# Rotation tables loaded once, stores on ScalarE's queue, x and query weights loaded at other times, in an encoder layer on eight cores

### What is the reference?

```python
h = rms_norm(x, norm1_g)                            # x (1, 8192, 2048) float32
qa, ka, va, qb, kb, vb = split(h @ w_in)            # 8 + 8 + 8 heads A; 8 query, 2 key, 2 value heads B; head_dim 128
out_a = dilated_window_attention(qa, ka, va)        # (window, dilation) = (128, 1), (512, 4), (2048, 16), ALiBi
qb_ = apply_rope(rms_norm(qb, q_norm_g), cos, sin)  # 2-D axial rotary positions
kb_ = apply_rope(rms_norm(kb, k_norm_g), cos, sin)
out_b = gqa_block_attention(qb_, kb_, vb)           # all 8192 keys
x = x + concat([out_a, out_b]) @ w_out
x = x + peer_ffn(rms_norm(x, norm2_g), ...)         # queries (2048 x 2048), top 16 of product keys, 16384 experts
out = rms_norm(x, final_g)
```

### What does the change do?

- The rotation tables lay in a 2 KB place that was loaded once for each of 24 groups, after the group before had used it. Those of the first stage are now loaded at once, 16 of 24 token tiles into the place of the last x chunk (index 11), which is loaded after the last query group has used them, and 8 into two places of their own. Those of the second set of jobs come in two loads (`rope3`, `rope4`).
- The stores of V, K, Q and the row norms of the first stage are issued by ScalarE, right behind the operation that makes them, and V is stored for each job. SyncE keeps the loads. The row norms come back in two parts instead of one.
- Of x only the first chunk is loaded beside the first two weight loads. After it, three chunks are under way at a time instead of four.
- The squares of a group move from GpSimd to VectorE. ScalarE takes the square roots ahead of the evictions.
- K, V and Q of the window are read back later. Mixer B takes the key tiles 24 to 63 first and then 0 to 23. V is laid out by head group, and half of the query weights are issued when mixer B's fourth head has ended, the other half after the eighth, as all were before; the order of the query blocks follows.
- The tiles of the output projection that the first head of mixer B takes in between start 8 tiles later.

```diff
             self.tA = at(R1, kb + 16, [128, 512])
-            self.rope = at(R1, kb + 18, [128, 4, 128])
             self.kr = at(R1, kb + 20, [128, 1024], BF16)
...
     post1, post3 = Post(64), Post(56)
+    ropeW = hwin[:, 11, :, :].bitcast(F32).rearrange("p a b -> p (a b)").rearrange("p (a b) -> p a b", a=16)
+    rope2 = [at(R1, 82, [128, 4, 128]), at(R1, 101.25, [128, 4, 128])]
+    rope3 = at(R1, 40, [128, 8, 128])
+    rope4 = at(R1, 80, [128, 32, 128])
+    iota = at(R1, 80, [128, 128])
...
     KT_B = at(H, 0, [128, 2, S], BF16)
-    V_B = at(H, 32, [128, 64, 260], BF16)
-    V_B4 = V_B.rearrange("p t (h c) -> p t h c", h=2)
+    V_B = at(H, 32, [128, 2, 64, 130], BF16)
+    V_B4 = V_B.rearrange("p h t c -> p t h c")
     Wkv3 = at(H, 64.5, [128, 16, 512], BF16)
...
             FILL_AT.setdefault(7 + 14 * i + int(1.5 * m), []).append((i, m))
-            FILL_AT0.setdefault(22 + 10 * i + m, []).append((i, m))
-    QRY = [(b, 0) for b in range(4)] + [(b, 1) for b in range(4)] + [(b, hf) for b in range(4, 16) for hf in range(2)]
+            FILL_AT0.setdefault(30 + 8 * i + m, []).append((i, m))
+    BLOCKS = [0, 1, 2, 3, 8, 9, 10, 11, 4, 5, 6, 7, 12, 13, 14, 15]
+    QRY = [(b, hf) for hf in range(2) for b in BLOCKS[0:4]] + [(b, hf) for b in BLOCKS[4:16] for hf in range(2)]
...
     SCHED = [item for _, item in sorted(timed, key=lambda z: z[0])]
+    KTILES = list(range(24, 64)) + list(range(24))
...
+    def rope_of(gi):
+        kind, num, t0, J = GROUPS[gi][0:4]
+        if t0 < 16:
+            return ropeW[:, t0:t0 + J, :], 0, "w"
+        if t0 < 24:
+            return rope2[t0 // 4 - 4], 1, "2"
+        if t0 < 32:
+            return rope3[:, t0 - 24:t0 - 20, :], 0, "3"
+        return rope4[:, t0 - 32:t0 - 28, :], 1, "4"
...
-        def rope_load(gi):
-            kind, num, t0, J, Hh, ml = GROUPS[gi]
-            if gi >= 1:
-                q.wait_ge(v_post, (gi - 1, "D"))
-            post = post1 if gi < NG1 else post3
-            e.dma_start(out=post.rope[:, 0:J, :], in_=ropeT[:, t0:t0 + J, :]).then_inc(d_rope.sem, d_rope.step(gi, 16))
         for i in range(4):
             staged(i)
+        e.dma_start(out=ropeW[:, 8:16, :], in_=ropeT[:, 8:16, :]).then_inc(d_rope[0].sem, d_rope[0].step("w", 16))
+        e.dma_start(out=ropeW[:, 0:8, :], in_=ropeT[:, 0:8, :]).then_inc(d_rope[0].sem, d_rope[0].step("w", 16))
+        q.wait_ge(v_ones, "iota")
+        for i in range(2):
+            e.dma_start(out=rope2[i], in_=ropeT[:, 16 + 4 * i:20 + 4 * i, :]).then_inc(d_rope[1].sem, d_rope[1].step("2", 16))
+        staged(4)
+        staged(5)
         q.wait_ge(v_fold, 1)
         e.dma_start(out=Wkvd, in_=Wkv1.rearrange("p a b -> p (a b)")).then_inc(d_wks.sem, d_wks.step("all", 16))
-        def spill(m):
-            for gi in groups_at(m, 0, 0, NJ1):
-                rope_load(gi)
-            if m in (2, 3):
-                staged(m + 2)
-            if 1 <= m <= NJ1 and JOBS[m - 1][0] == "kv":
-                ck = JOBS[m - 1][1]
-                q.wait_ge(v_rs, m - 1)
-                e.dma_start(out=rd[2 * ck:2 * ck + 2, :].rearrange("t p -> p t"),
-                            in_=rstdT[:, 2 * ck:2 * ck + 2]).then_inc(
-                    d_rd.sem, d_rd.step("all", 16))
-            for gi in groups_at(m, 1, 0, NJ1):
-                kind, C = GROUPS[gi][0:2]
-                if kind == "k":
-                    q.wait_ge(a_ev, m - 1)
-                    s = KORDER.index(C) % 2
-                    e.dma_start(out=Vd[C], in_=vst[s].rearrange("p a b -> p (a b)")).then_inc(d_vst[s].sem, d_vst[s].step(C, 16))
-            for gi in groups_at(m, 3, 0, NJ1):
-                kind, num = GROUPS[gi][0:2]
-                q.wait_ge(a_kT, gi)
-                src = kst[gi % 2]
-                if kind == "k":
-                    e.dma_start(out=Kd[num].rearrange("p h t -> p (h t)"), in_=src).then_inc(
-                        d_kst[gi % 2].sem, d_kst[gi % 2].step(gi, 16))
-                else:
-                    half, i = num
-                    e.dma_start(out=Qd[:, 4 * half:4 * half + 4, 256 * i:256 * i + 256],
-                                in_=src.rearrange("p (h t) -> p h t", h=4)).then_inc(d_kst[gi % 2].sem, d_kst[gi % 2].step(gi, 16))
...
-        for m in range(NJ1 + 3):
-            spill(m)
-            if m == 13:
-                q.wait_ge(v_fold, 5)
-                a_weight(0)
-                a_weight(1)
-            if m == NJ1:
-                q.wait_ge(d_rd, "all")
-                e.dma_start(out=rb, in_=rd.rearrange("t p -> (t p)").unsqueeze(0).to_broadcast([128, WIN])).then_inc(
-                    d_rb.sem, d_rb.step("all", 16))
+        def rows_load(part):
+            lo, hi = (0, 16) if part == 0 else (16, 24)
+            e.dma_start(out=rb[:, lo * 128:hi * 128],
+                        in_=rd[lo:hi, :].rearrange("t p -> (t p)").unsqueeze(0).to_broadcast([128, (hi - lo) * 128])).then_inc(
+                d_rb.sem, d_rb.step(part, 16))
+        q.wait_ge(v_fold, 5)
+        a_weight(0)
+        a_weight(1)
+        q.wait_ge(d_rd, 0)
+        rows_load(0)
+        q.wait_ge(d_rd, 1)
+        q.wait_ge(d_rb, 0)
+        rows_load(1)
         for wp in range(2, 6):
...
                 mask_load(h + 1)
-            if h == 7:
+            if h == 6:
                 q.wait_ge(p_prj, (7, 13, 3))
...
                 e.dma_start(out=Wkv3.rearrange("p a b -> p (a b)"), in_=Wkvd).then_inc(d_wkl.sem, d_wkl.step("all", 16))
-                for i in range(2):
-                    q.wait_ge(d_kst[i], NG1 - 2 + i)
-                    q.wait_ge(d_vst[i], KORDER[4 + i])
-                q.wait_ge(g_fold, 23)
-                for C in range(6):
-                    e.dma_start(out=KT_B[:, :, C * 512:(C + 1) * 512], in_=Kd[C]).then_inc(d_kl.sem, d_kl.step("all", 16))
-                    e.dma_start(out=V_B[:, 4 * C:4 * C + 4, :].rearrange("p a b -> p (a b)"), in_=Vd[C]).then_inc(
-                        d_vl.sem, d_vl.step("all", 16))
-                e.dma_start(out=QT_B, in_=Qd).then_inc(d_ql.sem, d_ql.step("all", 16))
+                q.wait_ge(v_prj, TURN["p", 7, 13])
+                e.dma_start(out=rope3, in_=ropeT[:, 24:32, :]).then_inc(d_rope[0].sem, d_rope[0].step("3", 16))
             q.wait_ge(v_prj, TURN["T", h])
             e.dma_start(out=Md[:, h, :], in_=mixS[h % 2]).then_inc(d_md[h % 2].sem, d_md[h % 2].step(h, 16))
+        for i in range(2):
+            q.wait_ge(d_kst[i], NG1 - 2 + i)
+        for i in range(3):
+            q.wait_ge(d_vst[i], 9 + i)
+        q.wait_ge(g_fold, 23)
         q.wait_ge(p_pv, 135)
-        for gi in range(NG1, len(GROUPS)):
-            rope_load(gi)
+        e.dma_start(out=rope4, in_=ropeT[:, 32:64, :]).then_inc(d_rope[1].sem, d_rope[1].step("4", 16))
+        e.dma_start(out=QT_B, in_=Qd).then_inc(d_ql.sem, d_ql.step("all", 16))
+        q.wait_ge(p_job, (NJ - 4, 1))
+        for C in range(6):
+            e.dma_start(out=KT_B[:, :, C * 512:(C + 1) * 512], in_=Kd[C]).then_inc(d_kl.sem, d_kl.step("all", 16))
+            e.dma_start(out=V_B[:, :, 4 * C:4 * C + 4, :].rearrange("p h t c -> p h (t c)"), in_=Vd[C]).then_inc(
+                d_vl.sem, d_vl.step("all", 16))
         q.wait_ge(d_md[0], 6)
...
             ck = LOAD[i]
-            if i >= 4:
-                q.wait_ge(d_x[i % 4], LOAD[i - 4])
+            if i == 1:
+                q.wait_ge(d_stg[0], 0)
+                q.wait_ge(d_stg[1], 1)
+            if i >= 3:
+                q.wait_ge(d_x[(i - 3) % 4], LOAD[i - 3])
+            if i == 11:
+                q.wait_ge(v_post, ([g[1] for g in GROUPS].index((1, 3)), "D"))
             e.dma_start(out=hwin[:, ck, :, :].rearrange("p a b -> p (a b)"), in_=xc[ck]).then_inc(d_x[i % 4].sem, d_x[i % 4].step(ck, 16))
-        for i in range(4):
+        for i in range(11):
             x_window(i)
-        def raw_squares(gi):
-            post = post1 if gi < NG1 else post3
-            q.wait_ge(a_ev, GROUPS[gi][5])
-            if gi >= 1:
-                q.wait_ge(v_post, (gi - 1, "o1"))
-            raw = post.raw[gi % 2]
-            e.tensor_tensor(post.sq, raw, raw, ALU.mult).then_inc(g_sq.sem, g_sq.step(gi))
...
+        x_window(11)
         q.wait_ge(d_const, "all")
-        for m in range(NJ1 + 1):
-            if m < NJ1 and JOBS[m][0] == "kv" and LOAD.index(JOBS[m][1]) + 4 < 12:
-                x_window(LOAD.index(JOBS[m][1]) + 4)
-            for gi in groups_at(m, 1, 0, NJ1):
-                raw_squares(gi)
-            if m == NJ1 - 1:
-                a_fold(0)
-                a_fold(1)
+        a_fold(0)
+        a_fold(1)
         for wp in range(2, 24):
...
             x_load(m)
-        for m in range(NJ1 + 1, NJ + 2):
-            if m + 3 < NJ:
-                x_load(m + 3)
-            for gi in groups_at(m, 1, NJ1, NJ):
-                raw_squares(gi)
+        for m in range(NJ1 + 4, NJ):
+            x_load(m)
         q.wait_ge(v_post, (len(GROUPS) - 1, "kr"))
...
```

(103 more changed lines are left out.)

### Where does the old version spend its time?

One profiled execution on the slowest core, in us unless ns is written; L12 is line 12 of the kernel. 1 busy time (PEld: TensorE's weight loads), 2 busy tenths in 40 slices (PEclk: granted clock), 3 DMA queues, 4 the chain that ended last, 5 costly groups with the idle time before them and its releaser, 6 DMA issues.

```text
span 3771.8 us, 65700 instructions; the slowest of 8 cores (3746.6 to 3771.8 us)
## 1 busy us (share of the span) xinstructions
PE 3440.8 (91%) x24536; PEld 1898.0 (50%) x24536; DVE 1808.1 (48%) x5160; ACT 1247.5 (33%) x1585; POOL 383.5 (10%) x374
## 2 busy tenths in 40 slices
PE   3566999997789999988999999999999999999998
PEld 1223767775346666653444444444444444444444
DVE  1564344442550000012178998888942444444446
ACT  2222222224568999962123333333330000000002
POOL 0112111110110000000011111111110000000000
PEclk9788999998899999998999999999999999999999
DMA  9756121117535111047055666656699756765762
GB/s 207 94 69 97 46 72 66 51 54 170 109 92 105 45 46 35 29 119 186 1 109 119 134 143 143 146 123 138 149 205 274 183 136 146 173 147 134 169 161 108
DMA packets 145366, 446.27 MB, mean 118 GB/s; under 512 B 17184, under 2 KB 24224, under 8 KB 131104
## 3 DMA queue, kind: packets, MB, share of 16 engines
q0 software_dynamic: 45088, 185.13, 29.2%
q1 hardware_dynamic: 81536, 223.39, 20.1%
q10 hardware_dynamic: 18432, 33.56, 2.9%
HBM read 525.38 MB, written 101.75 MB: 166 GB/s over the span
## 4 chain that ended last, share of the span: by engine, by line
PE 74%; DVE 9%; DMA 9%; issue 3%; ACT 2%; POOL 1%; SPq 1%; another core or an unknown queue 1%; DVEq 0%; ACTq 0%; POOLq 0%
PE psA L1049 18%; PE psA L1110 11%; PE psB L1110 11%; PE psB L940 6%; PE psA L926 6%; PE psB L836 6%; PE psB L831 5%; PE psA L1032 3%; DMA arena<-ropeT 3%; PE psA L773 2%; DMA arena<-x1p 2%; PE psB L871 1%; PE psB L962 1%; PE psA L855 1%; DVE arena L1642 1%
## 5 line engine op out<-in xcount | busy, mean ns | idle before, releaser
L1049 PE MATMUL psA<-arena 128*128 128x512 bf16 x4096 | 917.4, 382 | 1.3 <-DMA arena<-UT_l 1.3
L1049 PEld LDWEIGHTS psA<-arena 128*128 128x128 bf16 x4096 | 396.7, 98 | 457.1 <-issue 14.1
L1229 ACT ACTIVATE arena<-psA 128x1024 bf16<-128x1024 f32 x512 | 503.4, 1022 | 35.4 <-PE psA L926 17.0
L1110 PE MATMUL psA<-arena 128*128 128x512 bf16 x2048 | 456.8, 382 | 7.2 <-DVE arena L1659 7.2
L1110 PE MATMUL psB<-arena 128*128 128x512 bf16 x2048 | 452.5, 379 | 0.0
L1293 ACT ACTIVATE arena<-psA 128x512 bf16<-128x512 f32 x256 | 152.7, 597 | 634.6 <-PE psA L1049 624.3
L940 PEld LDWEIGHTS psB<-arena 128*128 128x128 bf16 x4096 | 275.4, 98 | 131.6 <-issue 12.4
L1110 PEld LDWEIGHTS psA<-arena 128*128 128x128 bf16 x2048 | 201.3, 98 | 252.7 <-issue 13.9
L940 PE MATMUL psB<-arena 128*128 128x129 bf16 x4096 | 320.0, 221 | 5.5 <-DVE arena L1518 4.3
L1110 PEld LDWEIGHTS psB<-arena 128*128 128x128 bf16 x2048 | 200.4, 98 | 241.6
L1642 DVE TENSOR_SCALAR arena<-arena 128x128 bf16<-128x128 bf16 x1024 | 314.7, 307 | 0.0
(11 more groups left out here) (147 smaller groups left out, 3490.7 us busy)
## 6 DMA issues: line engine op xcount, KB each, us to landing
arena<-UT_l POOLq DMA_DIRECT2D x128, 512.0 KB, 6.9
arena<-V_l POOLq DMA_DIRECT2D x128, 512.0 KB, 20.5
arena<-xc POOLq DMA_DIRECT2D x32, 1024.0 KB, 16.6
Ad<-arena SPq DMA_DIRECT2D x128, 256.0 KB, 6.6
Gd<-arena SPq DMA_DIRECT2D x64, 512.0 KB, 8.7
arena<-Ad SPq DMA_DIRECT2D x16, 2048.0 KB, 20.5
arena<-Gd ACTq DMA_DIRECT2D x128, 256.0 KB, 7.1
arena<-wap SPq DMA_DIRECT2D x24, 1024.0 KB, 7.4
```

Source lines behind the costliest of these rows:

```text
L1049: ins = e.matmul(bank(hc % 4), UT[c % 3][:, dk, :], h2T[:, dk, half * 512:(half + 1) * 512], start=(dk == 0), stop=(dk == 15))
L1110: ins = e.matmul(bank(k % 8), AT[g % 2][:, j, tt * 128:(tt + 1) * 128], Vc[g % 2][:, j, oc * 512:(oc + 1) * 512], start=(j == 0), stop=(j ...
L1229: e.activation(out=B_E[n % 3], in_=psA[:, n % 2 * 1024:n % 2 * 1024 + 1024], func=AF.Exp, scale=SCALE).then_inc(a_bexp.sem, a_bexp.step(n))
```

### How long did it take before?

| | |
|---|---|
| time before | 3766.75 us, median of 3 runs (3757.68 to 3918.78) |
| the profiled execution's own time | 3773.33 us |
| its span, slowest core | 3771.8 us (cores: 3746.6 to 3771.8) |
| PE busy | 3440.8 us (91%) |
| DVE busy | 1808.1 us (48%) |
| ACT busy | 1247.5 us (33%) |
| POOL busy | 383.5 us (10%) |
| mean granted clock | 0.964 to 0.968 |

### What was predicted before the run?

TensorE bounds the kernel except in stretches where it waits. Opening stretch 83 us, rotation table 32 us and query weights 14 us sum to 129 us, so 3766.75 falls to 3638 us, between 3595 and 3695 us.

### What happened to the run time?

New time over old: 0.9759, so faster.

The changed kernel takes 3675.89 us (median of 4 runs), the kernel before 3767.07 us (median of 4): 91 us less. The ratio of after to before is 0.9759, with a 95% interval of 0.9727 to 0.979. In some executions one half of the chip (cores 0 to 3 or cores 4 to 7) ran at a lower granted clock; they stay out of the ratios, and of such a trace only the cores of the other half are compared.

The account below looks back on a forecast made before the run.

Parts of the forecast that it names:

- The first weights: Opening stretch: the first job's weights take 45.45 us beside four x chunks, some 28 us beside one; 18 us less.
- The folding of the first query weights: Opening stretch: TensorE's 54.0 us wait shrinks by 15 us as weights come sooner, though x chunks still stream beside them.
- Resident tables: Opening stretch: of 107.6 us waiting for rotated keys and queries, only 35 us counted, given VectorE's squares and ScalarE's stores.
- Its rival: ScalarE's 38 stores at about 3 us, 114 us, plus late last x chunk: 3780 us; no separate chance (within 2%: 0.12).
- The tables: Opening stretch: small rotation tables, loaded after the previous group and behind spills, make most of the 107.6 us; now resident.
- The squares on VectorE: Opening stretch: VectorE takes over the squares, above 1 us for each of 14 groups, limiting the tables' gain to 35 us.
- The row norms in two parts: End of opening stretch: two thirds of the norms fetched early, and the first projections need only those; 15 us less.
- The second set of jobs: Third stretch: TensorE's 39.04 us stop for a rotation table, now loaded a head ahead; 32 us less, other waits remain.
- Half of the query weights early: After the attention: half the 8 MB loads four heads earlier, so about half of 27 us comes back, 14 us.

### Why was the prediction right in its total and wrong about the first stage?

The forecast was 3638 us, 129 us less, within 3595 to 3695 us. The kernel took 3675.89 us, 91 us less. The main cause of the gain is in the second set of jobs, whose rotation table no longer waits behind the loads of K, V and Q: that stretch gave 46 us of the 106 us by which the cores were ahead at the experts, and 31 us of them went when the old order was put back. The main cause of the shortfall is in the 20 jobs of the first stage: ScalarE, which evicts them, was held by its own stores and by places of V and K that came free late. They took 7 us longer (262.4 to 269.4 us in the mean of the cores) where 50 us less were forecast. That the total still fell into the range was luck in part: 57 us were missing there, and the other stretches together gave some 34 us more than forecast.

- **The first weights come 18 us sooner with one chunk of x beside them.** Right by the traces, though not tested by itself: the first job started at 31.5 instead of 52.9 us, 21 us sooner. The load of the first weights took 22.61 us on the chain instead of 45.45.
- **The folding of the first query weights costs 15 us less.** The wait itself did fall, from 54.0 to 31.1 us, but nothing of it reached the end of the 20 jobs, because the next waits took it back.
- **Resident tables bring 35 us of the 107.6 us that TensorE waited for rotated keys and queries.** This step failed. The wait for rotated data did fall to 40.6 us, but ScalarE became the engine that stalls. Stores that it issues itself held it for 24.6 and 26.4 us where such an issue takes 0.34 to 0.52 us in the median, and V had three places of one job each, so the fourth job had to wait for the landing of a store behind x and weights. The runs show that both hold the stage, and that taking away one alone changes little. With the stores put back on SyncE the wait for the landing of a V store was 59.9 to 68.4 us, and mixer A's first score block came at 354.7 instead of 360.4 us. With six places for V and the stores still on ScalarE it came at 370.1 us, against 369.1 us on four cores of the same chip with three places. With both it came at 321.6 us, 39 us sooner than in the changed kernel; the 20 jobs then took 231 us, 31 us less than before the change, and the kernel took 3634.45 us. (Two traces of the same first stage differ by up to some 9 us, so the 6 us are within the noise and the 39 us are not.) The prediction gave the issues no term of their own: it took 35 of the 107.6 us on account of them and of the squares. Its rival had an even price of 3 us for each of 38 stores, which no run shows; on the slowest core two issues took some 25 us, one of a Q store 6.41 us, and the medians are 0.34 to 0.52 us. The two long ones came at 110 and 145 us, when the DMA engines were full (busy share 1.01 from 50 to 150 us). It had not looked at the number of V's places at all.
- **The tables.** With a table loaded for each group again the first score block came 12 us later and the kernel took 3689.52 us. So the tables, with the order of loads that belongs to them, were worth some 12 us. The first of them lands late, after 48.47 us on the chain before the first group; that larger loads share the engines with it is likely, but was not tested.
- **The squares on VectorE cost over 1 us a group.** They take 1.22 us. But the multiplication that writes the keys in bf16 fell from 2.33 us (mean from 150 to 300 us, with GpSimd at the squares) to 1.23 us, and the first multiplication by the gain from 1.57 to 1.23 us. From one group to the next VectorE needs 9.5 us after, squares included, where its groups follow without a wait, and 10.2 us before; its other operations are as long as before. So the move was free. The lines stand under the last heading.
- **The row norms in two parts bring 15 us.** 21 us, not tested by itself: from the end of the 20th job to the first score block 59.5 instead of 80.4 us.
- **The second set of jobs gains 32 us because its table no longer stands behind window loads.** The mechanism was right: with K, V and Q read back ahead of the tables, cores 0 to 3 lost 31 us again, each in a single wait of TensorE (31.7 us on core 0). The term was too small, since the prediction had left the wait for the key and value weights as it was. They are now issued one head sooner in SyncE's order; TensorE waited 9.8 to 12.1 us for them on every core before and on none after, and from the last score block of mixer A to the 21st job it takes 4.5 instead of 15.4 us: a further 11 us.
- **Half of the query weights early bring 14 us.** 20 us in the trace. With all of them late, the stretch grew by 17 us (100.1 against 83.0 us on the same four cores), so the early half is the main cause. In the two lines of 50 us TensorE stood idle 18 us instead of 27. The granted clock there hardly changed (0.90 against 0.88), so it explains little of it; the price of the step was a little low, and its mechanism held.
- **ScalarE's issuing and the late last chunk of x eat the whole gain.** It did not: the issues and V's places together eat some 39 us of it. The last chunk cost little: the chain shows 20.63 us of its load before the last job, but TensorE, busy with the job before it meanwhile, waited only 0.65 us for it.

The Trainium skill (DMA: Bandwidth & Descriptors, "Issuing engines are not separate DMA queues") says that the loads and stores of all engines share the same 16 DMA engines, and that issuing on several engines only saves the issuing engine's time, which is usually small beside the transfer. The first half agrees with the runs: the slowest store of V landed after 101.3 us when ScalarE issued it and after 64.5 us when SyncE did (core 4 of both traces). On the second the measurement decides: the issue was small as a rule (0.52 us), but 24.6 and 26.4 us while the DMA engines were full, and that fell on the engine that evicts.

What stays open: why the issue is held for 25 us (how much a queue takes before it holds its issuer) was not measured by itself; the runs show only when it happens. The gains of the first weights and of the row norms (21 us each) and the 11 us of the key and value weights are read from traces, without a run that takes them back alone. Of the 46 us of the second set of jobs 4 us, and the 4 us of mixer B, have no known cause.

### What carries over to other kernels?

Before a store moves to the engine that makes its data, look at how full the DMA engines are at that time: a blocked issue there stalls the evictions behind it. On an engine that only issues it delays what stands behind it in that queue, which can cost as much: 31 us when SyncE issued the window loads ahead of a table. When a buffer is cut into smaller places, count how many jobs lie between a store and the reuse of its place, and compare that with the slowest landing in that stretch, not with the median. And order a queue by what is waited for first: 0.5 MB of table behind 5 MB that was needed much later cost 31 us of TensorE.

### What did the runs show of the hardware?

VectorE's operations on two operands got faster when GpSimd stopped working beside it. Groups by line of VectorE, before, 150 to 300 us (shapes, count, busy us, mean ns, idle):

```profile
L1401 DVE TENSOR_TENSOR arena<-arena 128x1024 bf16<-128x1024 f32 x10 | 23.3, 2329 | 2.1 <-DVE arena L1396 2.1
L1374 DVE TENSOR_TENSOR arena<-arena 128x1024 f32<-128x1024 f32 x10 | 15.7, 1569 | 43.6 <-DMA arena<-ropeT 39.3 <-ACT arena L1172 3.9
```

and after, 195 to 280 us, the same two operations and the squares:

```profile
L1387 DVE TENSOR_TENSOR arena<-arena 128x1024 f32<-128x1024 f32 x8 | 9.8, 1226 | 5.3 <-ACT arena L1167 4.7
L1389 DVE TENSOR_TENSOR arena<-arena 128x1024 f32<-128x1024 f32 x8 | 9.8, 1220 | 0.0
...
L1415 DVE TENSOR_TENSOR arena<-arena 128x1024 bf16<-128x1024 f32 x7 | 8.6, 1225 | 1.2 <-DVE arena L1410 1.2
```

The write of the keys falls from 2329 to 1225 ns and the gain from 1569 to 1226 ns, 1.45 us together, more than the 1.22 us of the squares. The trace before shows the cause one by one, here with a square of GpSimd (L645) beside the write and without one:

```profile
264.57 1.89 POOL L645 TENSOR_TENSOR arena<-arena 128x1024 f32<-128x1024 f32 x1 [16.76 <-DVE arena L1396]
264.71 2.83 DVE L1401 TENSOR_TENSOR arena<-arena 128x1024 bf16<-128x1024 f32 x1 [0.17 <-DVE arena L1396]
...
297.37 1.22 DVE L1401 TENSOR_TENSOR arena<-arena 128x1024 bf16<-128x1024 f32 x1 [0.17 <-DVE arena L1396]
```

From 150 to 300 us nine of these twenty operations began within 0.4 us of a square and took 2.60 to 2.94 us; the other eleven took 1.22 or 1.23 us. The Trainium skill (GPSIMD Engine Reference, "Specifications") says that GpSimd shares its SBUF interfaces with VectorE, with contention where a VectorE instruction has two SBUF inputs; these have two, and the trace agrees.

The other surprise was the issue of a DMA that holds ScalarE for 24.6 us at a median of 0.52 us. SyncE shows the same: with the stores on SyncE and six places for V one issue of a row-norm store of 1 KB held it for 20.77 us (core 4), at a median of 0.38 us.
